# Two late weight chunks loaded as 120 rows and 8 rows instead of 128 rows at once

## What was changed

Chunks 68 and 84 are issued as two transfers each, rows 0 to 119 and rows 120 to 127, both of which count up the buffer's semaphore by 16. The waits for these chunks, and for every later one in the same buffers, count 16 more for each. The bytes, the buffers, the order and all the work of the other engines stay.

```diff
+UNEVEN = {68: 120, 84: 120}
...
         def wait_loaded(eng, chunk):
             c = CHUNK_NO[chunk]
             first_use = sum(SLOT[i] == SLOT[c] for i in range(FIRST))
-            eng.wait_ge(raw_ready[SLOT[c]], 16 * (SLOT_USE[c] + 1 - first_use))
+            uneven = sum(SLOT[i] == SLOT[c] for i in UNEVEN if i <= c)
+            eng.wait_ge(raw_ready[SLOT[c]], 16 * (SLOT_USE[c] + 1 - first_use + uneven))
...
+                if c in UNEVEN:
+                    n = UNEVEN[c]
+                    sp.dma_start(raw[SLOT[c]][0:n, :], stream[c][0:n, :]).then_inc(raw_ready[SLOT[c]], 16)
+                    sp.dma_start(raw[SLOT[c]][n:P, :], stream[c][n:P, :]).then_inc(raw_ready[SLOT[c]], 16)
+                    continue
                 sp.dma_start(raw[SLOT[c]][:], stream[c]).then_inc(raw_ready[SLOT[c]], 16)
```

## The computation

```python
proj = x @ w_in                                   # 1024 x 10240: conv, attention, memory, gates
out_a = (c_b * conv3(c_c * c_h)) @ w_conv_out
out_b = rms_norm(diff_attention(q, k, v, rel_bias, lam)) @ w_diff_out
out_c = cross_attention(mq, mem @ w_mem_kv) @ w_mem_out
merged = ga * out_a + gb * out_b + gc * out_c     # sigmoid gates
x = layer_norm(ALPHA * x + merged @ w_o)
f = jnp.square(jax.nn.relu(x @ w_mlp1)) @ w_mlp2
x = layer_norm(ALPHA * x + f)
```

## The kernel as it stood

| | us |
|---|---|
| median of 3 runs | 331.18 (330.06 to 331.27) |
| profiled execution, its own time | 334.2 |
| profiled span, slowest core (core 2) | 332.4 |
| spans of the 8 cores | 327.6 to 332.4 |
| granted TensorE clock of the cores | 0.981 to 0.991 |
| TensorE busy | 304.1 (91%) |
| VectorE busy / ScalarE busy | 107.9 / 59.8 |
| stream queue q1, share of 16 engines' span | 94.0% (104.50 MB) |
| a chunk from issue to landing, median | 27.3 |

### One profiled run, no edit

How to read it: one execution, slowest core, us unless ns; L and a number is a source line. 1 busy time by engine, 2 the same in 40 slices (tenths; PEclk the granted TensorE clock), 3 DMA queues, 4 the chain that set the end, 5 groups by cost and what they waited for, 6 DMA issues and landing times.

```text
span 332.4 us, 4690 instructions; the slowest of 8 cores (327.6 to 332.4 us)
## 1 busy us (share of the span) xinstructions
PE 304.1 (91%) x1940; PEld 172.5 (52%) x1940; DVE 107.9 (32%) x230; ACT 59.8 (18%) x129; POOL 7.4 (2%) x21
## 2 busy tenths in 40 slices
PE   6999999999999999999999999999889976667693
PEld 3434464545445557777767798656255423313241
DVE  0008997684956664112111123222130000000003
ACT  1100062461011353223211122220000000000000
POOL 0000200000000000000004000000000000000000
PEclk9999999999999999999999999999979999989999
DMA  7999999999999999999999999999999999999931
GB/s 170 324 322 342 308 342 326 329 344 336 337 341 336 345 329 346 319 338 341 336 340 317 332 332 342 335 326 348 331 333 337 336 333 344 334 333 339 317 123 37
DMA packets 16980, 105.42 MB, mean 317 GB/s; under 512 B 2176, under 2 KB 2440, under 8 KB 4800
## 3 DMA queue, kind: packets, MB, share of 16 engines
q1 hardware_dynamic: 16464, 104.50, 94.0%
q0 software_dynamic: 480, 0.60, 0.7%
q10 hardware_dynamic: 16, 0.02, 0.1%
HBM read 104.83 MB, written 0.28 MB: 316 GB/s over the span
## 4 chain that ended last, share of the span: by engine, by line
PE 75%; DMA 21%; DVE 1%; issue 0%; ACTq 0%; DVEq 0%
PE acc L915 31%; DMA raw<-stream 20%; PE part L935 18%; PE part L1136 7%; PE part L915 6%; PE part L1172 2%; PE turn L1153 2%; PE turn L1101 1%; PE turn L1115 1%; PE turn L1108 1%; DMA gate_rows<-gate_in 1%; PE turn L1064 1%; PE turn L1125 1%; PE turn L1090 1%; PE turn L1070 1%; PE acc L1038 0%
## 5 line engine op out<-in xcount | busy, mean ns | idle before, releaser
L915 PE MATMUL acc<-raw,consts_sb 128*64 128x256 f32 x512 | 59.6, 383 | 0.0
L935 PE MATMUL part<-raw,raw 128*128 128x512 f32 x128 | 58.9, 620 | 0.0
L915 PEld LDWEIGHTS acc<-raw,consts_sb 128*64 128x64 f32 x512 | 35.1, 137 | 24.1 <-issue 8.3
L935 PEld LDWEIGHTS part<-raw,raw 128*128 128x128 f32 x128 | 25.1, 199 | 32.9 <-issue 32.7
L915 PE MATMUL part<-raw,h 128*64 128x512 f32 (+1 forms) x144 | 31.8, 574 | 9.1 <-DMA raw<-stream 9.0
L915 PE MATMUL acc<-raw,x 128*64 128x256 f32 x256 | 31.5, 395 | 7.6 <-DMA raw<-stream 7.5
L915 PEld LDWEIGHTS acc<-raw,x 128*64 128x64 f32 x256 | 18.5, 142 | 22.1 <-DMA raw<-stream 13.1
L780 DVE TENSOR_SCALAR stage<-acc 128x256 f32<-128x256 f32 x8 | 3.4, 425 | 70.3 <-PE acc L915 70.3
L915 PEld LDWEIGHTS part<-raw,h 128*64 128x64 f32 x144 | 9.4, 139 | 25.2 <-DMA raw<-stream 14.1
L831 DVE SCALAR_TENSOR_TENSOR near_ch<-raw,consts_sb,near_ch 128x512 f32<-128x512 f32 x28 | 18.8, 745 | 0.0
L831 DVE SCALAR_TENSOR_TENSOR near_cc<-raw,consts_sb,near_cc 128x512 f32<-128x512 f32 x28 | 18.8, 745 | 0.0
(11 more groups left out here) (162 smaller groups left out, 303.7 us busy)
## 6 DMA issues: line engine op xcount, KB each, us to landing
raw<-stream SPq DMA_DIRECT2D x95, 1024.0 KB, 27.3
raw<-stream SPq DMA_DIRECT2D x16, 256.0 KB, 9.3
skew<-bias_rows POOLq DMA_DIRECT2D x4, 136.0 KB, 9.5
consts_sb<-consts SPq DMA_DIRECT2D x1, 341.0 KB, 11.5
out<-rows SPq DMA_DIRECT2D x2, 128.0 KB, 1.8
onehot_sb<-bias_table SPq DMA_DIRECT2D x1, 73.0 KB, 13.7
gate_rows<-gate_in ACTq DMA_DIRECT2D x4, 5.0 KB
sides<-gate_in POOLq DMA_DIRECT2D x4, 1.0 KB, 6.5
```

The source lines that it names most:

```text
L915: mm = pe.matmul(dst[a * T:(a + 1) * T], stationary[a], moving[a], start=start, stop=stop)
L935: mm = pe.matmul(part[f][:], w[:, cols], tile(raw[SLOT[CHUNK_NO["xT", half]]], k), start=half == 0 and k == 0, stop=half == 1 and k == KH - 1)
```

## Expected

The stream was taken to bound the end; relieving a lagging last queue would gain at most 6 us, taken as 4.5 us since other cores and unprofiled runs may lag less, giving 326.7 us, range 324.3 to 331.3 us.

## On the chip

Slower: a run takes 2.1% more time than it did.

| | before | after |
|---|---|---|
| median, us | 330.73 (330.06 to 331.27) | 337.86 (335.88 to 339.14) |
| ratio | | 1.021 (95% interval 1.016 to 1.027) |
| span of the slowest core in the profile, us | 332.4 (core 2) | 335.6 (core 3) |
| spans of the 8 cores, us | 327.6 to 332.4 | 328.2 to 335.6 |

The kernel became 2.1% slower, 7.1 us by the medians. The profiled executions show less than half of that, 3.2 us (334.2 us before and 337.4 after, by their own times), as the profiled execution of the kernel before lies 3.5 us above its median. Two single runs of the last two experiments, 354.18 us of the changed kernel and 347.93 us of the kernel before, were in a slow state and are in no ratio.

What follows compares the result with a forecast made beforehand.

Steps and rivals of the forecast that it cites:

- 8 rows of 8 KB take one queue 3.1 us, 0.39 us a row: Stream from about 269 us: the rate of one queue with the 16 DMA engines full at 338 GB/s.
- One queue lags at the end: Stream after 315 us: one queue works to about 325, the other fifteen finish near 318.4, 6 to 7 us ahead.
- If the last queue is the one that lags: End of the stream: relieved of 2 x 8 rows, it ends near 319.2, TensorE about 1 us later instead of 326.2.
- The instruction fetches as the source of the lag: DMA engines: fetches are 0.4% of 16 x 332 us, 21 us of engine time, which may fall on few engines.
- The strongest way to the other side: Laggard not last, or 120 rows cut otherwise: two more rows for it, 0.8 us, 332.2 us; slower by over 0.5%: 0.07.
- The end, norm and store "follow unchanged": After TensorE's last matmuls: the second layer norm and store take 6 us as before.

Runs made afterwards that it cites:

- the last two experiments: Against the kernel before, on another occasion: the changed kernel unaltered, ratio 1.018; chunks 68 and 84 as rows 32 to 91, 0 to 31, 92 to 127, ratio 1.010.

## Review

### Why the prediction was wrong

**The main cause.** The prediction had the kernel 4.5 us faster, at 326.7 us; it became 7.1 us slower. The two chunks cut as 120 and 8 rows run slow, on all queues at once. Packets of 8 KB took 0.66 us on average at the first of them, against 0.39 before, 96% of them over 0.5 us, and the core's stream fell for some 5 us to 208 GB/s from 326, and at the second to 187 from 341. The stream bounds the end of this kernel, so this is what made it 2.1% slower (1.016 to 1.027). What makes it slow is where the rows of a transfer lie: cut as rows 0 to 63 and 64 to 127, with the same number for all 16 queues, the two chunks cost 1.6%; with the 64-row transfer put at rows 32 to 95 and the rest in two small ones they cost 0.7%; cut by columns, each transfer with all 128 rows, 0.1%, within the noise. Four chunks cut as 120 and 8 rows cost 3.8%, 3.2 us a chunk: 2.6 us on the mean of the cores, and the rest because the cores drift apart and the slowest one counts.

**"8 rows of 8 KB take one queue 3.1 us, 0.39 us a row", applied to the 120 rows.** This was the step that failed with the greatest weight. The rate was taken from whole chunks, and the sum gave the cut transfer the same. It measured 0.66 us a packet. The cost term should have been about 3.2 us for each chunk cut, as measured with four chunks cut this way, instead of 0.4 us for the one row more that the 8-row transfer gives some queues.

**One queue lags at the end.** Right that there is a lag, and about right in size, but it is seldom one queue alone. As the queues were busy for only 4.4 us on average after 315 us while chunk 95 landed at 318, the prediction had fifteen queues 6 to 7 us ahead of one. The increments of the kernel before show the last landing of chunk 96 behind the middle queue by 5.9 us on average of the cores, 8.5 on core 2, the slowest. But a second queue lags 3.3 to 6.9 us too on seven of the eight cores.

**"If the last queue is the one that lags."** This step failed too, and with it the whole gain. The change took its 2 x 8 rows from the sixteenth queue, and this wasn't the one that lags, where the traces can tell. If it were, the lagging queue would have no landing in the cut chunk. After the change, on core 3, the chunk before the first cut one landed 3.7 us late on one queue (226.9 against 223.2 for the next), and the cut chunk's own increments still end with one that stands alone, 231.5 after 228.6. On core 4 two stand alone (231.3 and 231.6, then 227.1): there the lagging queue took rows of both transfers. Instead the queue furthest ahead, 2.5 us ahead of the middle one on average before, ran 2.5 to 5 us ahead after the first cut chunk and 4.9 to 7.7 us after the second: the rows came off a queue of the ordinary pack. With 12 rows taken off the last queue in a mild cut (rows 32 to 91 first, then 0 to 31 and 92 to 127) the kernel came to 1.010 of the kernel before, where the like cut without that relief, rows 32 to 95 first, came to 1.007. By these landings the place of the lagging queue differs from core to core, so no fixed relief of one queue would serve all eight.

**The instruction fetches as the source of the lag.** Not shown. Their 16 packets of 16 KB took some 1.1 us each, 18 us in all, but none of the traces tells on which queues they fall.

**The strongest way to the other side, 332.2 us.** Both of its conditions came true: another queue lagged, and the rows were cut in another way than a whole chunk's. Its price, 0.8 us, counted rows and left out how fast they move; the measured loss is 7.1 us.

**The end, norm and store "follow unchanged".** Nearly. In the profiled execution core 3 had a granted clock of 0.81 from 251 us on, so that the last 40 matmuls took 6.53 us instead of 5.80; from their end to the end of the span it is 6.2 us in both. This is 0.7 us of one execution, beside landings that were later by 3 to 5 us. On a second occasion, with no stretch at 0.81 in the trace, the change cost 1.8% (1.013 to 1.024).

**What stays open.** The change costs as much as the cut in rows 0 to 63 and 64 to 127 or somewhat more (1.021 and 1.018 against 1.016, with intervals that overlap). Whether this is the blocks of 8 rows colliding longer, the one extra row on some queues, or the wider spread between the queues was not taken apart. No run moves the rows in SBUF alone or in HBM alone. Which queue lags, and why, is open too.

### What to carry to other kernels

A load that is cut by partitions is another transfer than the whole one, not the same one in two parts: before rebalancing queues by moving rows, measure the GB/s while the cut transfer runs, or cut by columns, which cost nothing that shows here. A cost that differs between cores weighs more than its mean when the slowest core is the metric. A DMA share of 1.00 says that queues are occupied, not that they move data at their rate; read GB/s beside it, and the packets' times. And a queue that is thought to lag must be named by its landings, on all cores, before work is moved off it.

### What the runs showed of the hardware that was not expected

- **Placement of a transfer's rows.** 64 rows over 16 queues: rows 0 to 63, then 64 to 127, left no packet of 8 KB at 309 ns from 220 to 225 us (mean 664); with rows 32 to 95 first, 18% were below 330 ns (mean 520).
- **Packets of half a row are no slower in sum.** With the chunk cut by columns, packets of 4 KB took a median of 159 ns (mean 224) from 220 to 225 us, those of 8 KB beside them 309 (mean 323), and the core moved 349 GB/s from 220 to 230 us.
- **A granted clock between its levels of 1.2 and 2.4 GHz.** In the first profile of the change four cores, 0 to 3, were at 0.81 of 2.4 GHz from 249 to 251 us on for some 80 us, nearly to the end, and sixteen matmuls took 2.33 us instead of 1.95:

```profile
core 0: 332.6 us, clock 0.936
core 1: 330.1 us, clock 0.946
core 2: 333.0 us, clock 0.947
core 3: 335.6 us, clock 0.940
core 4: 333.5 us, clock 0.968
core 5: 332.9 us, clock 0.981
core 6: 328.2 us, clock 0.987
core 7: 333.1 us, clock 0.979
```

The kernel before, with the same matmuls, had no stretch at 0.81 on any core. In the other three executions of the changed kernel on that occasion, of which only the cores' means are on record, the low ones (0.93 to 0.95) were cores 2 to 5, cores 0 to 3, and cores 2 and 3, so not always one whole die.
